# The first mixer's per-head norm weight moves from GpSimd into the copies of the turned rows, and the last memory pair's value products move inside the first unit of the output product

## The chip, the cores and the metric

The program runs as one launch on one core of a Trainium2 chip. The metric is the device time of that launch in microseconds (us), lower is better. The profiled execution is one of those launches, recorded by the hardware profiler; its span runs from the first to the last instruction.

## What is computed

Two decoder blocks in a row over 256 tokens of width 1024, all in float32. The change touches only the first mixer of the first block: differential attention with six heads and a small attention over a memory with four heads of width 64, which share one output product.

```python
def rms_norm(x, g):
    y = xf * lax.rsqrt(jnp.mean(xf * xf, axis=-1, keepdims=True) + EPS)
    return (y * g.astype(F32)).astype(x.dtype)

    # diff_attention: o has shape (B, S, 6 heads, 128)
    a = (p[:, :, 0] - lam * p[:, :, 1]).astype(v.dtype)
    o = rms_norm(o, subln_g) * (1.0 - lam_init)        # subln_g: 128 weights, the same for every head

    # diff_attention_mixer
    o = diff_attention(...)                            # 768 columns: k blocks 0 to 5 of 128
    om = memory_attention(...)                         # 256 columns: k blocks 6 and 7
    return jnp.concatenate([o, om], axis=-1) @ w_out
```

The weight `subln_g` (the program's input `a_subln`) multiplies column d of every head, whatever the token. Once the rows of `mix` are turned, so that columns lie across the partitions, it is one number per partition.

## The kernel before

The rows of the mixer's result lie in `mix` (128 partitions of tokens, two token tiles, 1024 columns). Every large product is made of float32 split into a high and a low part: weights come from HBM in units of 1 MB through a ring of six raw buffers, ACT rounds a unit to `w_hi` (`split_hi`, L1062), DVE subtracts to get `w_lo` (`split_lo`, L1693), and PE multiplies hi by hi (L2824), lo by hi (L2825) and hi by low weights (L2832). One unit of the output product is 2 token tiles x 4 k blocks x 3 = 24 matmuls of 512 columns. The left operand is split in the same way: PE turns a pair of k blocks of `mix` into a PSUM bank (`turn_pair`, L2880), ACT copies it to `hT_hi` (L1290) and DVE subtracts that copy from the bank to get `hT_lo` (L2074).

Each engine's work is written out by hand as a program of its own; a wait on a semaphore holds everything that is written after it on that engine.

**The attention loop.** Items 0 to 5 are the differential heads, items 6 and 7 are two pairs of memory heads. For each head DVE takes the maxima of the scores, ACT the exponentials, and DVE mixes the two maps: a reciprocal (L1796), a tiny `scalar_tensor_tensor` on 128 x 2 (L1798), and two larger ones (L1804). PE turns the mixed map (L2928), ACT copies it (L1184), PE multiplies by the values (L2938), and DVE's `value_out` copies the values into `mix` (L1812) and sums their squares (L1815). In round n DVE does `mixed(n)`, the maxima of item n + 2, and `value_out(n - 1)`. A memory pair's `value_out` is a reciprocal (L1822) and a multiplication (L1825).

**The norm weight.** GpSimd waits for `value_out` of each head and multiplies that head's 128 columns of `mix` in both token tiles by the weight, which lies as a row in every partition of `gain`:

```python
for i in range(DA_HEADS):
    pool.wait_ge(*at(f"diff{i}", "out"))
    o = mix[:, :, i * P:(i + 1) * P]
    pool.tensor_tensor(o, o, gain[:, 0, 0:P]...broadcast_to([P, TILES, P]), ALU.mult)   # L930
```

Behind the last head DVE makes the heads' factors (L2057, L2059, with ACT's square root L1189 between them and the reciprocal L2062) and multiplies `mix` by them, two heads at a time (L2069), each time after a wait for GpSimd's two products.

**The way into the output product.** PE does the value products of item 6, turns pairs 0 and 1 of `mix`, does the value products of item 7, waits for `hT_lo` of pair 1, and begins unit 0 of `a_out`. Between the first token tile's hi products and the second's a function given as `inner` turns pairs 2 and 3. Pair 3 is the memory part, so its turn waits for `value_out` of item 7. DVE does `value_out(6)`, `hT_lo` of pairs 0 and 1, `value_out(7)`, `split_lo` of unit 0, `hT_lo` of pairs 2 and 3. When item 7 is out, GpSimd also begins the loads of `w_ada` (L692 to L701), which feed additions that DVE spreads over the dense stage.

**The prologue.** GpSimd's queue issues the six column loads of other norm weights (`load_column`, L885, 4 bytes per partition and k block) and then nine small loads; SP's queue loads the large weights.

Of the kernel before, what the change touches and what calls it, by code (L numbers as in the profile page):

```python
# [28 lines left out]
P = 128  # L29
# [128 lines left out]
def program(nc, A, consts, buckets, out, semaphores, numbers, known, stages, capacity):  # L158
# [17 lines left out]
    with ctx:  # L176
# [115 lines left out]
        class Ring:  # L292
# [3 lines left out]
            def __init__(self, name, first=0, credit=0):  # L296
# [13 lines left out]
        loaded = {n: semaphore(f"in_{n}") for n in  # L310
                  ("con", "ident", "x", "mem", "lam", "rel", "lb", "router", "c", "wgate", "wrank", "chunks", "bgate", "bias0", "bias1", "first column", "columns", "late columns")}
        rel_stored = semaphore("rel_stored")
# [553 lines left out]
        def _(pool):  # L866
# [4 lines left out]
            def load_gain():  # L871

                n = uses[0]
                name = GAINS[n]
                src = A[name]
                if len(src.shape) == 2:
                    src = src[0]
                if n >= 2:
                    pool.wait_ge(*at("gain used", n - 2))
                pool.dma_start(gain[:, n % 2, 0:src.shape[0]], src.partition_broadcast(P)).then_inc(gain_in[n % 2], 16)  # L880
                uses[0] += 1
# [12 lines left out]
            for n in range(1, len(GAIN_COLS)):  # L894
                load_column(n, loaded["columns"])

            relx, onehot, relout = rel_places()
# [18 lines left out]
            if have("diff"):  # L916
                load_gain()
            if have("experts"):
# [3 lines left out]
                for e, again in [(e, 1) for e in range(EXPERTS)] + [(LAST, 0)]:  # L922
                    pool.dma_start(y_place(e, again).rearrange("p (a d) -> p a d", a=4),
                                   y_zero[:, :].unsqueeze(1).broadcast_to([P, 4, 256])).then_inc(y_cleared, 16)
            if have("diff"):
                pool.wait_ge(gain_in[0], 16)
                for i in range(DA_HEADS):
                    pool.wait_ge(*at(f"diff{i}", "out"))
                    o = mix[:, :, i * P:(i + 1) * P]
                    pool.tensor_tensor(o, o, gain[:, 0, 0:P].unsqueeze(1).broadcast_to([P, TILES, P]), ALU.mult)\  # L930
                        .then_inc(S("diff", "weighted", i), 1)
            if have("hgrn"):
# [11 lines left out]
            if have("route"):  # L944
                load_gain()
                pool.wait_ge(gain_in[0], 32)
                pool.wait_ge(*at("b_out", "added", 1))
                for t in range(TILES):
                    o = pool.tensor_tensor(mix[:, t, :], x[:, t, :], gain[:, 0, :], ALU.mult)
                o.then_inc(S("moe", "gained"), 1)  # L950
                S.also("gain used", 2)
                pool.wait_ge(*at("norm_moe", "h"))
                pool.dma_start(h_dram.rearrange("(t p) d -> p t d", p=P), y_rows[:, :, :]).then_inc(h_stored, 16)
# [95 lines left out]
        def _(act):  # L1049
# [235 lines left out]
            if have("a_out"):  # L1285
                S.stage("a_out")

                def mix_hi(n):
                    act.wait_ge(*at("mix_a", "turned", n))
                    act.activation(flat(hT_hi[:, 2 * n:2 * n + 2, :]), bank[6 + n % 2][:, :], ACT.Copy).then_inc(S("mix_a", "hi", n), 1)  # L1290

                act.wait_ge(ring.used, G["a_out"])
                for n in range(2):
                    mix_hi(n)
                split_hi(ring, G["a_out"] + 1, 0)
                for n in range(2, 4):
                    mix_hi(n)
                product("a_out", None)
# [380 lines left out]
        def _(dve):  # L1679
# [16 lines left out]
            def gain_row(n, width=D):  # L1696
                dve.wait_ge(gain_in[n % 2], 16 * (n // 2 + 1))
                return gain[:, n % 2, 0:width]
# [336 lines left out]
            if have("diff"):  # L2035
# [28 lines left out]
                for h in range(0, DA_HEADS, 2):  # L2064
                    for i in range(h, h + 2):
                        dve.wait_ge(*at("diff", "weighted", i))
                    o = mix[:, :, h * P:(h + 2) * P].rearrange("p t (h d) -> p t h d", d=P)
                    r = headsq[:, 2 * h:2 * h + 4].rearrange("p (h t) -> p t h", t=TILES)
                    dve.tensor_tensor(o, o, r.unsqueeze(3).broadcast_to([P, TILES, 2, P]), ALU.mult).then_inc(S("diff", "normed", h // 2), 1)  # L2069
                S.also("gain used", 0)  # L2070

                def mix_lo(n):
                    dve.wait_ge(*at("mix_a", "hi", n))
                    dve.tensor_tensor(flat(hT_lo[:, 2 * n:2 * n + 2, :]), bank[6 + n % 2][:, :],  # L2074
                                      f32(flat(hT_hi[:, 2 * n:2 * n + 2, :])), ALU.subtract).then_inc(S("mix_a", "taken", n), 1)

                value_out(a_items[DA_HEADS])
                for n in range(2):
                    mix_lo(n)
                value_out(a_items[DA_HEADS + 1])  # L2080
                S.also("mix_a")
            if have("a_out"):
                S.stage("a_out")
                split_lo(ring, G["a_out"], 0)
                for n in range(2, 4):
# [723 lines left out]
        def _(pe):  # L2809
# [305 lines left out]
            if have("a_out"):  # L3115
# [8 lines left out]

                def turn_second_half():
                    for n in range(2, 4):
                        turn_mix(n)

                for n in range(2):
                    turn_mix(n)  # L3130
                value_products(a_items[N - 1], None)
                pe.wait_ge(*at(a_items[N - 2].tag, "out"))
# [569 lines left out]
```

## Time and profile before

| what | us |
|---|---|
| median of 3 runs | 1809.1 |
| lowest and highest of them | 1804.7 and 1809.47 |
| the profiled execution | 1804.82 |
| its span | 1803.0 |
| around the span (difference of the two) | 1.8 |
| PE busy in the span | 1756.3 (97%) |
| DVE busy | 1410.2 (78%) |
| ACT busy | 1115.3 (62%) |
| GpSimd (POOL) busy | 133.6 (7%) |

Busy time overlaps between engines. PE is TensorE's matmuls, PEld its weight loads, which run beside the matmuls. An engine whose share is small can still decide the time where others wait for it, so the place of a wait counts for more than the shares. In the rows "idle before" stands in square brackets with the instruction that ended it.

### The profile page before, as it was taken

How to read it: one execution, taken by the hardware profiler on the slowest of the kernel's cores; microseconds unless marked ns; L12 is line 12 of the kernel's file. 1: busy time of each engine (PE TensorE's matmuls, PEld its weight loads, DVE VectorE, ACT ScalarE, POOL GpSimd, SP SyncE). 2: the span in 40 equal slices, each digit the busy share in tenths (PEclk: the TensorE clock that was granted, in tenths of full speed). 3: DMA queues.
4: the chain of work that ended last, by engine and by line, in shares of the span. 5: the costliest groups of instructions: out<-in, count | busy, mean ns of one | idle time of the engine just before them, and what ended most of it. 6: DMA issues, size and time to landing. Idle time of an engine off the chain costs nothing.

```text
span 1803.0 us, 22296 instructions
## 1 busy us (share of the span) xinstructions
PE 1756.3 (97%) x8389; PEld 1437.0 (80%) x8400; DVE 1410.2 (78%) x1217; ACT 1115.3 (62%) x1026; POOL 133.6 (7%) x162
## 2 busy tenths in 40 slices
PE   8989999999999999999999999999999989999998
PEld 6867888788768888888888888888888867878886
DVE  5567778767778888888888888888888877475556
ACT  6664444453467777777777777777777766543333
POOL 3020111022130000000000000000002010000000
PEclk9999999999999999999999999999999999999999
DMA  9637899653269999999999999999999985535550
GB/s 318 209 128 249 307 320 329 228 178 117 84 235 382 379 383 386 373 386 383 383 382 379 374 391 377 376 378 381 376 375 386 394 294 184 150 122 197 187 187 24
DMA packets 237421, 525.96 MB, mean 292 GB/s; under 512 B 17066, under 2 KB 40810, under 8 KB 237184
## 3 DMA queue, kind: packets, MB, share of 16 engines
q1 hardware_dynamic: 223376, 477.23, 73.4%
q0 software_dynamic: 13936, 47.32, 7.8%
q8 instruction: 64, 1.05, 0.2%
q14 instruction: 45, 0.37, 0.1%
HBM read 513.95 MB, written 10.53 MB: 291 GB/s over the span
## 4 chain that ended last, share of the span: by engine, by line
PE 90%; DVE 5%; ACT 2%; DMA 1%; issue 1%; SPq 0%; DVEq 0%; ACTq 0%
PE bank L2824 27%; PE bank L2825 27%; PE bank L2832 27%; PE bank L3280 1%; DVE w_lo L1693 1%; PE bank L2976 1%; ACT w_hi L1062 1%; DMA raw<-in_a_w_mem_kv 1%; DMA raw<-in_moe_w_down 1%; PE bank L2880 1%; PE bank L2938 1%; PE bank L2887 1%; PE bank L3639 0%; PE bank L2905 0%; PE bank L3314 0%
## 5 line engine op out<-in xcount | busy, mean ns | idle before, releaser
L1693 DVE TENSOR_TENSOR w_lo<-raw,w_hi 128x2048 fp32r<-128x2048 f32 x453 | 1040.3, 2299 | 212.5 <-ACT w_hi L1062 201.1
L1062 ACT ACTIVATE w_hi<-raw 128x2048 fp32r<-128x2048 f32 x453 | 867.4, 1916 | 471.3 <-PE bank L2825 343.8
L2824 PE MATMUL bank<-w_hi,slot_hi 128*128 128x512 f32 x896 | 355.2, 396 | 0.9 <-DVE slot_lo L2359 0.9
L2825 PE MATMUL bank<-w_hi,slot_lo 128*128 128x512 f32 x896 | 349.3, 390 | 0.0
L2824 PE MATMUL bank<-w_hi,hT_hi 128*128 128x512 f32 (+1 forms) x704 | 277.5, 395 | 7.1 <-DVE hT_lo L1758 2.5
L2825 PE MATMUL bank<-w_hi,hT_lo 128*128 128x512 f32 (+1 forms) x704 | 272.7, 388 | 0.0
L2832 PE MATMUL bank<-w_lo,slot_hi 128*128 128x512 f32 x896 | 240.7, 390 | 1.9 <-DVE w_lo L1693 1.9
L2832 PEld LDWEIGHTS bank<-w_lo,slot_hi 128*128 128x128 f32 x896 | 167.7, 188 | 39.3 <-DVE w_lo L1693 4.3
L2824 PEld LDWEIGHTS bank<-w_hi,slot_hi 128*128 128x128 f32 x896 | 168.3, 188 | 34.4 <-DVE slot_lo L2359 1.1
L2825 PEld LDWEIGHTS bank<-w_hi,slot_lo 128*128 128x128 f32 x896 | 168.4, 188 | 33.2
L2832 PE MATMUL bank<-w_lo,hT_hi 128*128 128x512 f32 (+1 forms) x704 | 173.5, 388 | 0.0
L2824 PE MATMUL bank<-w_hi,e_hid_hi 128*128 128x512 f32 x440 | 171.3, 389 | 0.0
L2825 PE MATMUL bank<-w_hi,e_hid_lo 128*128 128x512 f32 x440 | 171.2, 389 | 0.0
L2824 PEld LDWEIGHTS bank<-w_hi,hT_hi 128*128 128x128 f32 x704 | 132.5, 188 | 39.0 <-issue 4.6
L2825 PEld LDWEIGHTS bank<-w_hi,hT_lo 128*128 128x128 f32 x704 | 132.6, 188 | 25.7
L2832 PEld LDWEIGHTS bank<-w_lo,hT_hi 128*128 128x128 f32 x704 | 130.5, 188 | 27.0 <-DVE w_lo L1693 0.4
L2832 PE MATMUL bank<-w_lo,e_hid_hi 128*128 128x512 f32 x440 | 117.6, 389 | 0.0
L2832 PEld LDWEIGHTS bank<-w_lo,e_hid_hi 128*128 128x128 f32 x440 | 82.6, 188 | 17.2
L2825 PEld LDWEIGHTS bank<-w_hi,e_hid_lo 128*128 128x128 f32 x440 | 82.6, 188 | 17.1
L2824 PEld LDWEIGHTS bank<-w_hi,e_hid_hi 128*128 128x128 f32 x440 | 82.6, 188 | 17.1
L2824 PE MATMUL bank<-w_hi,hid_hi 128*128 128x512 f32 x208 | 82.1, 395 | 0.9 <-DVE hid_lo L1946 0.9
L2825 PE MATMUL bank<-w_hi,hid_lo 128*128 128x512 f32 x208 | 81.9, 394 | 0.0
(430 smaller groups left out, 1442.5 us busy)
## 6 DMA issues: line engine op xcount, KB each, us to landing
raw<-in_moe_w_gate_up SPq DMA_DIRECT2D x448, 512.0 KB, 5.8
raw<-in_moe_w_down SPq DMA_DIRECT2D x224, 512.0 KB, 5.8
raw<-in_w_ff SPq DMA_DIRECT2D x64, 512.0 KB, 4.4
work<-in_w_ada POOLq DMA_DIRECT2D x48, 512.0 KB, 5.5
raw<-in_dense_w_gate_up SPq DMA_DIRECT2D x44, 512.0 KB, 5.4
raw<-in_b_w_in SPq DMA_DIRECT2D x24, 512.0 KB, 5.0
raw<-in_w_in SPq DMA_DIRECT2D x24, 512.0 KB, 4.7
raw<-in_dense_w_down SPq DMA_DIRECT2D x22, 512.0 KB, 4.7
```

The costliest lines, as they stand in the source:

```text
L1062: act.activation(w_hi[:, g % SPLIT, 0:n], raw[:, g % RING, 0:n], ACT.Copy).then_inc(R.hi, 1)
L1693: dve.tensor_tensor(w_lo[:, g % SPLIT, 0:n], raw[:, g % RING, 0:n], f32(w_hi[:, g % SPLIT, 0:n]), ALU.subtract).then_inc(R.lo, 1)
L2824: pe.matmul(out_, hi, w_hi[:, s, c:c + w], start=(start and n == 0), stop=False, skip_group_check=True)
L2825: mm = pe.matmul(out_, lo, w_hi[:, s, c:c + w], start=False, stop=False, skip_group_check=True)
L2832: mm = pe.matmul(out_, hi, w_lo[:, s, c:c + w], start=False, stop=(stop and n == len(terms) - 1), skip_group_check=True)
L2880: mm = pe.transpose(bank[b][:, i * P:(i + 1) * P], src[:, t, k * P:(k + 1) * P], ident)
L2887: pe.matmul(bank[b][:, :], zero[:, :], con[:, 0:SEQ].bitcast(BF16), start=True, stop=True, skip_group_check=True)
L2938: mm = pe.matmul(it.values[:, c:c + it.dv], w, v, start=(n == 0), stop=(n == len(terms) - 1))
L2976: mm = pe.matmul(d.level_place(level, n), dk[r, h // d.per, t * P:(t + 1) * P], dq[r, h // d.per, t * width:(t + 1) * width], start=True, ...
L3280: mm = pe.transpose(bank[2 * p][:, k * P:(k + 1) * P], e_hid[:, k * P:(k + 1) * P], ident)
```

## The change

- GpSimd's six multiplications are gone, with DVE's waits for them. Its load of the weight as a row is gone as well; a counter keeps the buffers' order, and the third weight row is loaded without a wait.
- A new load on GpSimd's queue in the prologue puts the weight as a column, one number per partition, into `even[:, 0:1]`.
- ACT's copies of pairs 0 to 2 take the column as their scale. DVE's low parts of those pairs become `scalar_tensor_tensor` with the column as scalar. Pair 3, the memory part, stays as it was.
- PE's value products of item 7 move from ahead of unit 0 into `inner`, ahead of the turns of pairs 2 and 3. DVE's `split_lo` of unit 0 moves ahead of `value_out(7)`.

```diff
-                if n >= 2:
+                if n >= 3:
                     pool.wait_ge(*at("gain used", n - 2))
...
             for n in range(1, len(GAIN_COLS)):
                 load_column(n, loaded["columns"])
+            pool.dma_start(even[:, 0:1], A["a_subln"].rearrange("l p -> p l"), allow_slow_non_contiguous=True).then_inc(loaded["head column"], 16)
...
             if have("diff"):
-                load_gain()
+                uses[0] += 1
...
-            if have("diff"):
-                pool.wait_ge(gain_in[0], 16)
-                for i in range(DA_HEADS):
-                    pool.wait_ge(*at(f"diff{i}", "out"))
-                    o = mix[:, :, i * P:(i + 1) * P]
-                    pool.tensor_tensor(o, o, gain[:, 0, 0:P].unsqueeze(1).broadcast_to([P, TILES, P]), ALU.mult)\
-                        .then_inc(S("diff", "weighted", i), 1)
...
-                    act.activation(flat(hT_hi[:, 2 * n:2 * n + 2, :]), bank[6 + n % 2][:, :], ACT.Copy).then_inc(S("mix_a", "hi", n), 1)
-
+                    act.activation(flat(hT_hi[:, 2 * n:2 * n + 2, :]), bank[6 + n % 2][:, :], ACT.Copy,
+                                   scale=even[:, 0:1] if 2 * n < DA_HEADS else 1.0).then_inc(S("mix_a", "hi", n), 1)
+
+                act.wait_ge(loaded["head column"], 16)
...
-                    for i in range(h, h + 2):
-                        dve.wait_ge(*at("diff", "weighted", i))
...
+                dve.wait_ge(loaded["head column"], 16)
...
-                    dve.tensor_tensor(flat(hT_lo[:, 2 * n:2 * n + 2, :]), bank[6 + n % 2][:, :],
-                                      f32(flat(hT_hi[:, 2 * n:2 * n + 2, :])), ALU.subtract).then_inc(S("mix_a", "taken", n), 1)
+                    lo, hi = flat(hT_lo[:, 2 * n:2 * n + 2, :]), f32(flat(hT_hi[:, 2 * n:2 * n + 2, :]))
+                    if 2 * n < DA_HEADS:
+                        o = dve.scalar_tensor_tensor(out=lo, in0=bank[6 + n % 2][:, :], scalar=even[:, 0:1], in1=hi,
+                                                     op0=ALU.mult, op1=ALU.subtract)
+                    else:
+                        o = dve.tensor_tensor(lo, bank[6 + n % 2][:, :], hi, ALU.subtract)
+                    o.then_inc(S("mix_a", "taken", n), 1)
 
                 value_out(a_items[DA_HEADS])
                 for n in range(2):
                     mix_lo(n)
+                split_lo(ring, G["a_out"], 0)
                 value_out(a_items[DA_HEADS + 1])
                 S.also("mix_a")
             if have("a_out"):
                 S.stage("a_out")
-                split_lo(ring, G["a_out"], 0)
...
                 def turn_second_half():
+                    value_products(a_items[N - 1], None)
                     for n in range(2, 4):
                         turn_mix(n)
 
                 for n in range(2):
                     turn_mix(n)
-                value_products(a_items[N - 1], None)
                 pe.wait_ge(*at(a_items[N - 2].tag, "out"))
```

On PE, at the way into the output product, the order before was this (`work` holds ACT's turned copy of the memory maps, `con` the identity; waits name the engine and stage whose semaphore is awaited):

```order
L2938 MATMUL bank<-kv,work 128x64 [waits scalar_diff]
L2938 MATMUL bank<-kv,work 128x64 x7
L2824 MATMUL bank<-w_hi,hT_hi 128x512 [waits vector_diff,hi_ready,block_out]
L2825 MATMUL bank<-w_hi,hT_lo 128x512
L2824 MATMUL bank<-w_hi,hT_hi 128x512
L2825 MATMUL bank<-w_hi,hT_lo 128x512
L2824 MATMUL bank<-w_hi,hT_hi 128x512
L2825 MATMUL bank<-w_hi,hT_lo 128x512
L2824 MATMUL bank<-w_hi,hT_hi 128x512
L2825 MATMUL bank<-w_hi,hT_lo 128x512
L2880 MATMUL bank<-con,mix 128x128 [waits vector_diff,scalar_diff]
L2880 MATMUL bank<-con,mix 128x128 x3
```

and with the change (all lines of this part are one less):

```order
L2823 MATMUL bank<-w_hi,hT_hi 128x512 [waits vector_diff,hi_ready,block_out]
L2824 MATMUL bank<-w_hi,hT_lo 128x512
L2823 MATMUL bank<-w_hi,hT_hi 128x512
L2824 MATMUL bank<-w_hi,hT_lo 128x512
L2823 MATMUL bank<-w_hi,hT_hi 128x512
L2824 MATMUL bank<-w_hi,hT_lo 128x512
L2823 MATMUL bank<-w_hi,hT_hi 128x512
L2824 MATMUL bank<-w_hi,hT_lo 128x512
L2937 MATMUL bank<-kv,work 128x64 [waits scalar_diff]
L2937 MATMUL bank<-kv,work 128x64 x7
L2879 MATMUL bank<-con,mix 128x128 [waits vector_diff,scalar_diff]
L2879 MATMUL bank<-con,mix 128x128 x3
```

The value products of item 7 went behind the eight hi products of the first token tile and ahead of the turns of pairs 2 and 3.

On DVE, at the same place, before:

```order
L2069 TENSOR_TENSOR mix<-mix,headsq 128x2x256 [waits pool_main] x2
L1822 RECIPROCAL sums<-sums 128x4 [waits scalar_diff]
L1825 TENSOR_TENSOR mix<-bank,sums 128x2x2x64 [waits tensor_diff,vector_diff]
L2074 TENSOR_TENSOR hT_lo<-bank,hT_hi 128x512 [waits scalar_a_out] x2
L1822 RECIPROCAL sums<-sums 128x4 [waits scalar_diff]
L1825 TENSOR_TENSOR mix<-bank,sums 128x2x2x64 [waits tensor_a_out,vector_diff]
L1693 TENSOR_TENSOR w_lo<-raw,w_hi 128x2048 [waits unit_used,hi_ready]
L2074 TENSOR_TENSOR hT_lo<-bank,hT_hi 128x512 [waits scalar_a_out] x2
```

and with the change:

```order
L2063 TENSOR_TENSOR mix<-mix,headsq 128x2x256 x2
L1818 RECIPROCAL sums<-sums 128x4 [waits scalar_diff,in_head column]
L1821 TENSOR_TENSOR mix<-bank,sums 128x2x2x64 [waits tensor_diff,vector_diff]
L2070 SCALAR_TENSOR_TENSOR hT_lo<-bank,even,hT_hi 128x512 [waits scalar_a_out] x2
L1689 TENSOR_TENSOR w_lo<-raw,w_hi 128x2048 [waits unit_used,hi_ready]
L1818 RECIPROCAL sums<-sums 128x4 [waits scalar_diff]
L1821 TENSOR_TENSOR mix<-bank,sums 128x2x2x64 [waits tensor_a_out,vector_diff]
L2070 SCALAR_TENSOR_TENSOR hT_lo<-bank,even,hT_hi 128x512 [waits scalar_a_out]
L2073 TENSOR_TENSOR hT_lo<-bank,hT_hi 128x512 [waits scalar_a_out]
```

The waits for GpSimd are gone, unit 0's `w_lo` (L1693 before, L1689 now) stands ahead of item 7's values, and three of the four `hT_lo` have another form.

## Rows read from the trace of the kernel before

**Rows 1.** The page: engine totals over the span, and shares of the chain that ended last.
```profile
PE 1756.3 (97%) x8389; PEld 1437.0 (80%) x8400; DVE 1410.2 (78%) x1217; ACT 1115.3 (62%) x1026; POOL 133.6 (7%) x162
...
PE 90%; DVE 5%; ACT 2%; DMA 1%; issue 1%; SPq 0%; DVEq 0%; ACTq 0%
```

**Rows 2.** Busy time by window: stretch, its length, PE, PEld, DVE, ACT, POOL, granted clock, DMA.
```profile
107.00:124.00 17.00, 13.34 (x91) 8.28 (x89) 15.72 (x61) 12.07 (x42) 3.26 (x5) 1.00 0.56 187
...
132.00:138.00 6.00, 6.00 (x31) 5.02 (x32) 5.44 (x5) 2.91 (x4) 4.19 (x8) 1.00 0.36 121
```

**Rows 3.** Timeline of DVE, tiny products: start, duration, engine, line, operation, tiles.
```profile
104.44 0.22 DVE L1798 SCALAR_TENSOR_TENSOR sums<-sums,neg_lam 128x2 f32<-128x2 f32 x1
...
108.08 0.66 DVE L1798 SCALAR_TENSOR_TENSOR sums<-sums,neg_lam 128x2 f32<-128x2 f32 x1
...
112.16 0.58 DVE L1798 SCALAR_TENSOR_TENSOR sums<-sums,neg_lam 128x2 f32<-128x2 f32 x1
...
116.16 0.59 DVE L1798 SCALAR_TENSOR_TENSOR sums<-sums,neg_lam 128x2 f32<-128x2 f32 x1
...
120.17 0.58 DVE L1798 SCALAR_TENSOR_TENSOR sums<-sums,neg_lam 128x2 f32<-128x2 f32 x1
...
126.74 0.58 DVE L2059 SCALAR_TENSOR_TENSOR headsq<-headsq,sums 128x12 f32<-128x12 f32 x1
```

**Rows 4.** Timeline of GpSimd: first, fourth and last of six weight products, then two issues.
```profile
108.00 0.72 POOL L930 TENSOR_TENSOR mix<-mix,gain 128x256 f32<-128x256 f32 x1 [0.64 <-DVE headsq L1815]
...
120.01 0.72 POOL L930 TENSOR_TENSOR mix<-mix,gain 128x256 f32<-128x256 f32 x1 [3.28 <-DVE headsq L1815]
...
126.58 0.72 POOL L930 TENSOR_TENSOR mix<-mix,gain 128x256 f32<-128x256 f32 x1 [1.84 <-DVE headsq L1815]
...
163.94 0.53 POOL L701 DMA_DIRECT2D work<-in_w_ada  x1 [27.01 <-DVE work L1929]
```

**Rows 5.** Timeline of PE: the wait for a head's mixed map.
```profile
109.58 0.55 PE L2928 MATMUL bank<-con,work 128*128 128x128 f32 x3 [1.03 <-DVE work L1804]
```

**Rows 6.** Timeline of all engines on the way into the output product.
```profile
127.24 2.00 PE L2938 MATMUL bank<-kv,work 128*128 128x64 f32 x16 [1.07 <-ACT work L1182]
...
129.78 1.09 ACT L1290 ACTIVATE hT_hi<-bank 128x512 fp32r<-128x512 f32 x2 [1.24 <-PE bank L2880]
129.85 1.86 PEld L2938 LDWEIGHTS bank<-kv,work 128*128 128x128 f32 x16
...
130.41 1.29 DVE L2074 TENSOR_TENSOR hT_lo<-bank,hT_hi 128x512 fp32r<-128x512 f32 x2
...
131.93 0.19 PEld L2824 LDWEIGHTS bank<-w_hi,hT_hi 128*128 128x128 f32 x1 [0.21 <-DVE sums L1822]
...
131.96 0.42 DVE L1825 TENSOR_TENSOR mix<-bank,sums 128x256 f32<-128x256 f32 x1 [0.18 <-PE bank L2938]
...
133.65 1.02 PEld L2880 LDWEIGHTS bank<-con,mix 128*128 128x128 f32 x8
...
134.64 0.19 PEld L2824 LDWEIGHTS bank<-w_hi,hT_hi 128*128 128x128 f32 x1
```

**Rows 7.** Groups by form, DVE to 145 us: line, form, count, busy us, mean ns.
```profile
L1758 DVE SCALAR_TENSOR_TENSOR hT_lo<-bank,gain_col,hT_hi 128x256 fp32r<-128x256 f32 x24 | 9.9, 476 | 7.2 <-ACT hT_hi L1090 7.2
...
L2074 DVE TENSOR_TENSOR hT_lo<-bank,hT_hi 128x512 fp32r<-128x512 f32 x4 | 2.6, 686 | 0.7 <-ACT hT_hi L1290 0.6
...
L1825 DVE TENSOR_TENSOR mix<-bank,sums 128x256 f32<-128x256 f32 x2 | 0.8, 424 | 0.2 <-PE bank L2938 0.2
```

**Rows 8.** Groups by form, ACT from 90 to 135 us.
```profile
L1290 ACT ACTIVATE hT_hi<-bank 128x512 fp32r<-128x512 f32 x3 | 1.7, 595 | 3.1 <-PE bank L2880 3.1
...
L1127 ACT ACTIVATE proj<-bank,scale_of 128x512 f32<-128x512 f32 x2 | 1.3, 684 | 7.4 <-PE bank L2832 7.4
```

**Rows 9.** Timeline of GpSimd in the prologue: the load nearest to the new one.
```profile
11.58 0.72 POOL L907 DMA_DIRECT2D b_gate<-in_b_gla_gate  x1
...
28.44 0.56 POOL L913 DMA_DIRECT2D con<-in_consts  x1 [14.38 <-ACT kv L1127]
```

**Rows 10.** Busy time by window at the start of the dense stage, columns as in rows 2.
```profile
170.00:172.00 2.00, 0.83 (x4) 0.40 (x4) 1.03 (x3) 1.31 (x4) 0.00 (x0) 1.00 0.70 254
172.00:174.00 2.00, 1.28 (x3) 1.06 (x4) 1.85 (x3) 2.00 (x2) 0.00 (x0) 0.71 0.66 268
174.00:176.00 2.00, 2.00 (x6) 1.55 (x5) 1.93 (x1) 0.04 (x1) 0.53 (x1) 0.50 0.32 59
176.00:180.00 4.00, 4.00 (x18) 3.27 (x18) 2.84 (x3) 1.74 (x1) 1.06 (x2) 0.97 0.80 253
```

More of the change, by code:

```diff
@@ L310, in program @@
         loaded = {n: semaphore(f"in_{n}") for n in
-                  ("con", "ident", "x", "mem", "lam", "rel", "lb", "router", "c", "wgate", "wrank", "chunks", "bgate", "bias0", "bias1", "first column", "columns", "late columns")}
+                  ("con", "ident", "x", "mem", "lam", "rel", "lb", "router", "c", "wgate", "wrank", "chunks", "bgate", "bias0", "bias1", "first column", "columns", "head column", "late columns")}
         rel_stored = semaphore("rel_stored")
@@ L945, in _ @@
                 load_gain()
-                pool.wait_ge(gain_in[0], 32)
+                pool.wait_ge(gain_in[0], 16)
                 pool.wait_ge(*at("b_out", "added", 1))
@@ L1696, in gain_row @@
             def gain_row(n, width=D):
-                dve.wait_ge(gain_in[n % 2], 16 * (n // 2 + 1))
+                dve.wait_ge(gain_in[n % 2], 16 * ((n + 1) // 2))
                 return gain[:, n % 2, 0:width]
@@ L2069, in _ @@
                     dve.tensor_tensor(o, o, r.unsqueeze(3).broadcast_to([P, TILES, 2, P]), ALU.mult).then_inc(S("diff", "normed", h // 2), 1)
-                S.also("gain used", 0)
+                dve.wait_ge(loaded["head column"], 16)
                 def mix_lo(n):
                     dve.wait_ge(*at("mix_a", "hi", n))
-                    dve.tensor_tensor(flat(hT_lo[:, 2 * n:2 * n + 2, :]), bank[6 + n % 2][:, :],
-                                      f32(flat(hT_hi[:, 2 * n:2 * n + 2, :])), ALU.subtract).then_inc(S("mix_a", "taken", n), 1)
+                    lo, hi = flat(hT_lo[:, 2 * n:2 * n + 2, :]), f32(flat(hT_hi[:, 2 * n:2 * n + 2, :]))
[5 more added lines that the diff above has]
+                    o.then_inc(S("mix_a", "taken", n), 1)
                 value_out(a_items[DA_HEADS])
```

## The prediction

> **What bounds the kernel now.** I read the page first. PE is busy 97% of the span and holds 90% of the chain that ended last [rows 1], so nearly everywhere a microsecond of PE work costs a microsecond, and nearly nothing done by DVE, ACT or GpSimd costs anything. The question is whether the edited stretch, 100 to 135 us, is one of the exceptions. The view by windows says yes: from 107 to 124 us PE is busy 13.34 of 17.00 us while DVE is busy 15.72 [rows 2]. From 132 us on PE is full again. So the loop over the heads is DVE's, and the output product behind it is PE's. A saving on DVE counts in the loop and nowhere behind it; an instruction added to PE counts behind it and not in the loop.
>
> Then I read the timeline engine by engine. In the loop the reader should look at the tiny product L1798. On 128 x 2 numbers it takes 0.22 us in the first round shown and 0.66, 0.58, 0.59 and 0.58 us in the next four [rows 3]. Each slow one begins 0.08 to 0.16 us behind a GpSimd weight product and ends with it: GpSimd's runs from 108.00 to 108.72, DVE's from 108.08 to 108.74; GpSimd's from 120.01 to 120.73, DVE's from 120.17 to 120.75. The same is seen on L2059, 126.74 to 127.32 beside 126.58 to 127.30 [rows 3, 4]. PE waits 1.03 us for the mixed map that follows [rows 5]. So GpSimd's work, meant to be free, seems to hold DVE on the path.
>
> **Part one, GpSimd's products go.** Four L1798 fall to the 0.22 us of the undisturbed one: 0.44 + 0.36 + 0.37 + 0.36 = 1.53 us off the loop. Other work of a round has room: PE waits for it as shown, and a round's four idle matmuls on PE are there only to fill. L2059 falls too, by 0.36 us, but I cost it at nothing: its reader on ACT stands behind two copies, and PE turns pair 0 only when item 6's values end at 129.24 [rows 6], with DVE's factors applied before that. Gain: **-1.53**.
>
> The rows show overlap, not cause. The Trainium skill, page SBUF — State Buffer, section Who interferes with whom, gives the cause: DVE and GpSimd share one pair of ports as an exclusive lock, and a DVE instruction with two SBUF inputs contends with a GpSimd instruction that reads SBUF. By that rule the stall leaves with GpSimd's product and the sum is as here. If 0.58 us were what L1798 costs in that place anyway, the sum would be 1.53 us higher; that is a rival below. The trace agrees with the rule five times of five.
>
> **Part two, the column inside the copies.** A PSUM copy of 512 columns on ACT takes 595 ns without a column and 684 ns with one [rows 8], so each copy is 0.09 us longer. For DVE's new form the nearest rows are 476 ns for `scalar_tensor_tensor` on 256 columns and 424 ns for a two-input product on 256 [rows 7]: 0.05 us more, whatever the width, so about 0.74 us in place of 0.686. On the path stand ACT's first copy, then the two low parts, the second of which now waits for ACT's second copy: 129.78 + two copies 1.27 = 131.05, then about 0.1 of hand-over and overlap and 0.74 gives 131.9 in place of 131.70. Bounds 0.1 (only one step shows) and 0.3 (every step adds). I take **+0.20**. Pair 2 is turned inside unit 0 and its parts are needed only for unit 1, some 4 us later; its extra cost is covered by the products of unit 0.
>
> **Part three, item 7's values.** Before, the 16 weight loads of these products took 1.86 us from 129.85 to 131.71, between the turns and unit 0. The low part of pair 1 was ready at 131.70 and unit 0 began at 131.93 [rows 6]. So they lay wholly in a wait: they cost nothing where they were. Taken out, the wait stays, and unit 0 begins 0.05 to 0.23 us behind the low part. Gain 0 to 0.18, I take **-0.10**. Inside unit 0 PE has nothing to wait for, so all **+1.86** counts. Then comes a new wait: pair 3's turn needs `value_out(7)`. From the first load of these products to the start of its multiplication were 129.85 to 131.96, 2.11 us, plus 0.42 for it and 0.05 of signal = 2.58 us; the products and pair 2's turn (half of the 1.02 in the row) fill 2.37 [rows 6]. **+0.21**, between 0 and 0.5. `split_lo` of unit 0, 2.3 us on DVE ahead of `value_out(7)`, is done before the values are: DVE starts it when PE may start unit 0, and PE needs 1.72 us of products and 1.86 us of values first. Behind the waiting turn on PE stand the second tile's products; ACT and DVE wait for pair 3 but have until unit 1.
>
> **Part four, loads.** The new column load has 128 pieces; the nearest row is a column load twice as large, 0.72 us of GpSimd's queue [rows 9]. What stands behind it on that queue is shifted by at most that, and the queue then sits idle 14.38 us before its next wait ends. The pieces also pass beside the first weight units, for which ACT waits. Bounds 0 and 0.7, I take **+0.1**, as few pieces beside 1 MB. The dropped row load had no one waiting. The loads of `w_ada` begin some 2.5 us later, because item 7 is out later; GpSimd then waits 27.01 us for DVE to use them [rows 4], which covers it. The weight row of the expert stage now loads without a wait, in a buffer that has long been free.
>
> Sum: -1.53 + 0.20 - 0.10 + 1.86 + 0.21 + 0.10 = **+0.74 us**. The profiled execution took 1804.82 us (span 1803.0 and 1.8 around it), so I forecast 1805.6 us. The three runs shown lie at 1804.7, 1809.1 and 1809.47: that execution stands with the lowest, 4.3 us below the median. A median of the changed kernel may fall in either place.
>
> **Rivals.**
> - *TensorE's clock falls* (slower). With item 7's values gone, PE idles about 1.7 us between the turns and unit 0, where it was busy. At the dense stage PE was busy 0.83 of 2 us, and then the granted clock fell to 0.71 and 0.50, the lower of the two levels, and was back by 180 us [rows 10]. Low time there: 0.58 x 2 + 2 + 0.06 x 4 = 3.4 us, half of it lost = 1.7 us. Against: the waits of about 1 us in each round left the clock at 1.00, and nearly 3 us of work stand just before this one. It would give 0.74 + 1.7 = +2.4, 1807.3 us. It passes 0.3% only if the clock stays low for over 9 us. Chance 0.10.
> - *The loop does not shorten* (slower). L1798 keeps its 0.58 us, or ACT's exponentials, next in line with 12.07 of 17 us, set the rounds. Then 0.74 + 1.53 = +2.3, 1807.1 us. Chance 0.10.
> - *The values stay covered* (faster). If unit 0 hides them, as when the narrow products (64 columns) slip beside wide ones, the 1.86 and 0.21 go: -1.3, 1803.5 us. Against: their weight loads run one behind the other and PE is full from 132 us [rows 2, 6]. Chance 0.08.
> - *Forecast*: 0.70. The last 0.02 is for anything else.
>
> **How the numbers follow.** A measurement of this kernel tells no more than about 0.3% from no change, which is 5.4 us. Every case, the clock one too, lies inside it: from -1.3 to +2.4 us. What is left outside is the medians falling in different places of a spread of 4.8 us together with a case, and something I do not see: faster by over 0.3% 0.04, within 0.3% 0.90, slower by over 0.3% 0.06. The range starts at the fast rival, 1803.5, and reaches 1811.0: the slow place of the runs, 1809.5, plus the forecast and part of a slower case.
>
> **What would show it.** Right: all L1798 of the loop at 0.22 us; rounds of 3.6 us in place of 4.0; unit 0 of `a_out` beginning near 130.5 in place of 131.93, with PE idle about 1.7 us before it; 16 narrow products of 1.9 us between its two tiles and a wait of about 0.2 us before pair 3's turn; the second tile's products beginning near 135.3 in place of 134.64; clock at 1.00 throughout. Wrong: L1798 still at 0.58, a clock below 1.00 between 130 and 140 us, or unit 0 beginning later than 131. The forecast fails as a whole if the second tile begins under 133.6 or over 137, or if the difference comes from a stretch outside 100 to 140 us.

## The result, and the profile after

| | before | changed |
|---|---|---|
| median of 20 runs each, us | 1807.99 | 1810.87 |
| lowest and highest, us | 1804.7 and 1811.91 | 1806.67 and 1815.96 |
| profiled execution, us | 1804.82 | 1810.57 |
| its span, us | 1803.0 | 1808.7 |
| its mean granted clock | 0.997 | 0.994 |

The ratio is 1.0017, interval [1.001, 1.0024]: slower, by less than 0.3%. The forecast was 1805.6, the range 1803.5 to 1811.0. The 20 runs of before also show that its profiled execution lay among its lowest.

The page of the changed kernel, engine totals and shares of the chain that ended last:

```profile
PE 1759.5 (97%) x8389; PEld 1439.3 (80%) x8400; DVE 1408.9 (78%) x1217; ACT 1115.5 (62%) x1026; POOL 127.4 (7%) x156
...
PE 91%; DVE 5%; ACT 2%; issue 1%; DMA 1%; DVEq 0%; SPq 0%; ACTq 0%
```

Against [rows 1] GpSimd has six instructions fewer and 6.2 us less; PE has the same number of matmuls and 3.2 us more busy time, as the same work at a lower clock would have. Totals say no more.

The timeline of DVE in the changed kernel: the first maxima of the loop, then the first and the last of its tiny products in the stretch of [rows 3]:

```profile
103.71 0.29 DVE L1783 CUSTOM_DVE_ANT_0 work<-bank,work 128x128 f32<-128x128 f32 x1 [8.46 <-PE bank L2916]
...
107.04 0.22 DVE L1794 SCALAR_TENSOR_TENSOR sums<-sums,neg_lam 128x2 f32<-128x2 f32 x1
...
121.60 0.22 DVE L1794 SCALAR_TENSOR_TENSOR sums<-sums,neg_lam 128x2 f32<-128x2 f32 x1
```

All five take 0.22 us. Four rounds lie between these two, (121.60 - 107.04) / 4 = 3.64 us each; in [rows 3] the last four are 4.0 us apart. But the first maxima come at 103.71, and before they came at 101.11:

```profile
101.11 0.29 DVE L1787 CUSTOM_DVE_ANT_0 work<-bank,work 128x128 f32<-128x128 f32 x1 [8.42 <-PE bank L2917]
```

2.60 us are lost ahead of all that was changed except the loads. All later times are therefore counted from this instruction. The way into the output product, all engines, changed kernel:

```profile
130.87 1.26 ACT L1284 ACTIVATE hT_hi<-bank,even 128x512 fp32r<-128x512 f32 x2 [1.54 <-PE bank L2879]
131.59 1.41 DVE L2070 SCALAR_TENSOR_TENSOR hT_lo<-bank,even,hT_hi 128x512 fp32r<-128x512 f32 x2 [0.50 <-ACT hT_hi L1284]
...
133.26 0.77 PE L2823 MATMUL bank<-w_hi,hT_hi 128*128 128x512 f32 x1 [2.07 <-DVE hT_lo L2070]
133.39 0.34 PEld L2824 LDWEIGHTS bank<-w_hi,hT_lo 128*128 128x128 f32 x1
...
136.38 2.06 PEld L2937 LDWEIGHTS bank<-kv,work 128*128 128x128 f32 x16
...
138.31 0.48 PEld L2879 LDWEIGHTS bank<-con,mix 128*128 128x128 f32 x4
...
139.22 0.63 PE L2879 MATMUL bank<-con,mix 128*128 128x128 f32 x4 [0.19 <-issue]
139.57 0.19 PEld L2823 LDWEIGHTS bank<-w_hi,hT_hi 128*128 128x128 f32 x1
```

Unit 0's first load is at 133.23, 29.52 us from the first maxima (131.93 - 101.11 = 30.82 before), and the second tile's at 139.57, 35.86 us (134.64 - 101.11 = 33.53 before). Between the two the eight hi products take from 133.23 to 136.38 = 3.15 us, against 1.72 before [rows 6]: their weight loads last 0.33 in place of 0.19. The windows say why. For the changed kernel, in the prologue and here (stretch, length, PE, PEld, DVE, ACT, POOL, granted clock, DMA share, GB/s):

```profile
12.00:14.00 2.00, 0.00 (x0) 0.00 (x0) 0.00 (x0) 1.50 (x1) 2.00 (x4) 0.92 0.94 261
14.00:16.00 2.00, 1.45 (x4) 1.19 (x5) 1.56 (x1) 1.86 (x5) 0.62 (x1) 0.50 1.08 288
16.00:18.00 2.00, 2.00 (x6) 1.61 (x5) 2.00 (x5) 1.03 (x1) 0.00 (x0) 0.50 1.06 257
18.00:20.00 2.00, 2.00 (x6) 1.52 (x6) 1.39 (x2) 1.92 (x3) 0.00 (x0) 0.50 1.12 225
...
132.00:134.00 2.00, 0.74 (x2) 0.68 (x3) 2.00 (x3) 1.93 (x2) 0.00 (x0) 0.78 0.01 4
134.00:136.00 2.00, 2.00 (x7) 1.54 (x6) 1.29 (x2) 0.00 (x0) 0.00 (x0) 0.50 0.00 0
136.00:138.00 2.00, 2.00 (x16) 1.87 (x14) 0.00 (x0) 0.00 (x0) 0.00 (x0) 0.86 0.79 217
```

and for the kernel before, in the prologue:

```profile
14.00:16.00 2.00, 1.89 (x8) 1.61 (x9) 2.00 (x1) 1.42 (x4) 0.06 (x1) 1.00 1.02 281
16.00:18.00 2.00, 2.00 (x10) 1.64 (x9) 1.86 (x5) 0.37 (x1) 0.00 (x0) 1.00 1.15 242
```

So in this execution TensorE stood at the lower of its two levels (1.2 and 2.4 GHz) twice where before it stood at the higher: at 14 us, behind a wait of PE for the first weights, and at 134 us, behind the 2.07 us in which the values of item 7 used to run. The questions for the runs: does the change cause either, what is it worth without them, and which part is worth what.

### The profile page after: what moved, and what is told of

It reads as the page before. It is cut to its first block, busy times and chain, and to the rows that moved or that the text cites. A ratio compares the mean times of both kernels' runs of the same rounds, so it can differ in the third digit from the quotient of the medians.

```text
span 1808.7 us, 22287 instructions
## 1 busy us (share of the span) xinstructions
PE 1759.5 (97%) x8389; PEld 1439.3 (80%) x8400; DVE 1408.9 (78%) x1217; ACT 1115.5 (62%) x1026; POOL 127.4 (7%) x156
## 4 chain that ended last, share of the span: by engine, by line
PE 91%; DVE 5%; ACT 2%; issue 1%; DMA 1%; DVEq 0%; SPq 0%; ACTq 0%
PE bank L2823 28%; PE bank L2824 28%; PE bank L2831 27%; PE bank L3279 1%; DVE w_lo L1689 1%; PE bank L2975 1%; ACT w_hi L1056 1%; PE bank L2879 1%; DMA raw<-in_a_w_mem_kv 1%; PE bank L2937 1%; PE bank L2886 1%; PE bank L3638 0%; PE bank L2904 0%; PE bank L3313 0%; PE bank L3519 0%
## 5 line engine op out<-in xcount | busy, mean ns | idle before, releaser
L1689 DVE TENSOR_TENSOR w_lo<-raw,w_hi 128x2048 fp32r<-128x2048 f32 x453 | 1040.5, 2300 | 212.3 <-ACT w_hi L1056 200.8
```

The source lines that it names most:

```text
L1689: dve.tensor_tensor(w_lo[:, g % SPLIT, 0:n], raw[:, g % RING, 0:n], f32(w_hi[:, g % SPLIT, 0:n]), ALU.subtract).then_inc(R.lo, 1)
```

## Experiments

Each timed kernel has 11 or 12 runs beside runs of before on the same chip (33 for the first four, 35 for the next four, 23 for e11 and e12). "Second tile" is the distance in its profiled execution from the first maxima to the second tile's first load, and in brackets what it is above before's 33.53. e9, e10 and e13 to e18 are single profiled executions, and decide nothing by their times.

| run | median | mean | ratio to before | second tile |
|---|---|---|---|---|
| e1 values back | 1806.13 | 1805.91 | 0.9987 [0.9978, 0.9996] | 32.26 (-1.27) |
| e2 gap filled | 1808.21 | 1808.48 | 1.0002 [0.9993, 1.0011] | 34.34 (+0.81) |
| e3 move alone | 1810.72 | 1810.69 | 1.0014 [1.0005, 1.0024] | 35.65 (+2.12) |
| e4 column late | 1808.82 | 1809.02 | 1.0007 [0.9998, 1.0016] | 34.33 (+0.80) |
| e5 changed again | 1808.01 | 1809.01 | 1.0002 [0.9991, 1.0014] | 35.77 (+2.24) |
| e6 back and late | 1806.43 | 1806.11 | 0.9989 [0.9981, 0.9998] | 32.24 (-1.29) |
| e7 more fillers | 1804.73 | 1805.49 | 0.9984 [0.9974, 0.9994] | 32.23 (-1.30) |
| e8 column in before | 1807.80 | 1808.07 | 0.9999 [0.999, 1.0009] | 33.51 (-0.02) |
| e11 changed, both fills | 1806.44 | 1806.50 | 0.9989 [0.998, 0.9999] | 35.23 (+1.70) |
| e12 before, more fillers | 1806.82 | 1807.07 | 0.9995 [0.9985, 1.0005] | 33.53 (0.00) |

**The move undone (e1) and the move alone (e3).** In e1, on the changed kernel (DVE's two lines likewise back in their old order):

```diff
                 def turn_second_half():
-                    value_products(a_items[N - 1], None)
                     for n in range(2, 4):
                         turn_mix(n)
...
                     turn_mix(n)
+                value_products(a_items[N - 1], None)
```

e3 is the same edit with the signs turned, on the kernel before.

> The changed kernel with item 7's value products back ahead of unit 0 on PE, and unit 0's split_lo back behind value_out(7) on DVE. Theory (the move costs, the column pays): the loop keeps its 1.5 us, unit 0 begins about 1.3 us earlier than in the kernel before when counted from the first maxima of the loop, the second tile's turns follow at once, the granted clock stays 1.00 from 124 to 145 us; about 3.6 us faster than the changed kernel, 1.3 us faster than before (ratio 0.999). Rival (the prologue's new load is what costs): it stays about 2 to 3 us slower than before, as the changed kernel is, with the clock low at 12 to 22 us.

> The kernel before with the move alone (value products of item 7 inside unit 0, split_lo of unit 0 ahead of value_out(7)); GpSimd still multiplies by the weight. Theory: from the first maxima to the second tile's products 2.1 us more for the values and the wait and 1.5 us more for the clock, so 3.5 us slower than before (ratio 1.002), the clock low near 132 to 137 us. Rival (the move is free and the column costs): the same as before within 0.5 us.

The two medians lie on opposite sides of before, in the same batch: 1806.13 and 1810.72 against 1807.92. The distances give the parts: column without the move -1.27, move without the column +2.12. Together +0.85, and the whole change measures +0.80 to +0.81 where the clock holds (e2, e4): the parts add. e1's clock in the prologue had fallen too (0.50 from 14 to 20 us, first maxima at 103.61), so its gain is not the prologue's. Its mean lies 2.3 us below before, 1.0 more than the stretch gives; e3's lies 2.5 above, not the 3.5 expected. That the values cost nothing where they were is seen most directly in PEld's timeline of e6, which is e1 with the column's load later:

```profile
128.41 1.87 PEld L2937 LDWEIGHTS bank<-kv,work 128*128 128x128 f32 x16
130.72 0.19 PEld L2823 LDWEIGHTS bank<-w_hi,hT_hi 128*128 128x128 f32 x1 [0.44 <-DVE sums L1818]
...
132.46 1.02 PEld L2879 LDWEIGHTS bank<-con,mix 128*128 128x128 f32 x8
133.44 0.19 PEld L2823 LDWEIGHTS bank<-w_hi,hT_hi 128*128 128x128 f32 x1
```

Its first maxima are at 101.20, so unit 0 begins 29.52 us behind them, with 1.87 us of values ahead of it; in the changed kernel, with none, it is 29.52 too. e3's one profiled execution has the same kind of gap (PE idle 1.84 us) with the clock at 1.00, where the low clock was expected, so the move does not always bring it; and it has the low clock in the prologue, though it has no column load.

**The gap filled (e2).** Seven idle matmuls of 512 columns ahead of unit 0:

```diff
                 for n in range(2):
                     turn_mix(n)
+                run_idle(7, 1)
```

> The changed kernel with seven idle matmuls of 512 columns (into a bank that nobody uses then) in the gap between the turns of pairs 0 and 1 and unit 0. Theory (the clock falls because of the gap): clock 1.00 from 124 to 145 us, unit 0 begins at the same distance behind the loop as in the changed kernel, its eight hi products take 1.8 us in place of 3.1, and the kernel is 1.5 us faster than the changed one, 0.8 us slower than before. Rival (the clock falls there for another reason, as the narrow work before it): the clock falls as before and the time stays at that of the changed kernel.

The clock stayed at 1.00 from 122 to 144 us and the second tile came at +0.81. The mean is 1808.48 against 1810.94 for the changed kernel in its own batch, but e5, the same kernel as the changed one with other neighbours in time, has 1809.01, so the 2.5 us are not all the filler's. The clock in the trace decides little either: it also held in most executions without the filler, as shown below.

**The column's load (e4, e8).** In e4 the load is issued later, behind the store of the relative bias rows (`rel_rows`), at 38.44 us; in e8 it is added to the kernel before, where nothing reads it.

> The changed kernel with the column's load issued behind the store of the rel rows (near 37 us), where the row load was, instead of ahead of nine loads in the prologue. Theory (the prologue's fall of the clock is chance, as the spread of the kernel before shows it too): median within 0.5 us of the changed kernel. Rival (the load makes the first weight unit land later and PE's idle longer, so the clock falls at 12 to 22 us in more executions): 1 to 2.6 us faster than the changed kernel, and the spread of its times reaches the lowest ones more often.

> The kernel before with the column's load added in the prologue at the place of the change, used by nobody. If the load costs by itself (its pieces pass beside the first weight units, so PE waits longer and the clock falls more often): 0.5 to 1.5 us slower than before. If not: within 0.3 us of before. The span alone cannot tell, only the medians.

e8 has before's time, 0.9999 [0.999, 1.0009], and its first maxima at 100.64, earlier than before's 101.11: the load costs nothing that can be measured. e4's median lies 2 us below the changed kernel's 1810.87, as its rival said, but 0.8 above that of e5, the same changed kernel on another chip: this comparison decides nothing. Its clock fell in the prologue all the same (0.56 from 14 to 16 us), with the load gone from there. e4 has the gap of 2.07 us unfilled, and the clock at 1.00 in it.

**The changed kernel again (e5, and four single executions e13 to e16), the one before again (e17, e18).** No edit but blank lines.

> The changed kernel itself once more, beside the next three on one chip, since the first comparison of it was on another chip than the run with the late column. Theory (0.8 us of mechanism, the clock low in the gap in some executions at 1.5 us, and 0 to 1 us from the column's load in the prologue): 2 to 3 us slower than before, ratio 1.0010 to 1.0018. From the first maxima of the loop to the second tile's products either 34.3 us (clock 1.00 in the gap) or 35.9 us (clock fallen).

> The changed kernel, a further look for where the clock falls. Theory (the gap lets the clock fall in about half of the executions): of four such looks one to three show it below 1.00 between 130 and 138 us, and those have 35.8 us from the first maxima to the second tile's products, the others 34.3. Rival (the fall there was chance on one chip): none of the four.

e5 was expected 2 to 3 us slower than before, and was not: its mean is 0.7 above, its median 0.1 below. Its 12 runs lie in two groups, eight at 1806.2 to 1808.2 at a mean clock of 0.995 to 0.997, and four at 1811.4 to 1812.7 at 0.992 to 0.994. Its profiled execution was of the second, with the clock low in both places (0.69 and 0.50 from 132 to 136 us). The four single executions took 1806.79, 1807.43, 1808.36 and 1806.42 us. PE in e13, and its windows:

```profile
14.27 0.47 PE L2823 MATMUL bank<-w_hi,hT_hi 128*128 128x512 f32 x1 [3.41 <-ACT w_hi L1056]
...
130.17 0.47 PE L2823 MATMUL bank<-w_hi,hT_hi 128*128 128x512 f32 x1 [2.07 <-DVE hT_lo L2070]
```

```profile
130.00:132.00 2.00, 1.83 (x8) 1.58 (x9) 2.00 (x1) 0.84 (x1) 0.00 (x0) 1.00 0.00 0
132.00:134.00 2.00, 2.00 (x20) 1.96 (x19) 0.20 (x2) 0.00 (x0) 0.00 (x0) 1.00 0.36 45
134.00:136.00 2.00, 1.81 (x13) 1.43 (x12) 1.26 (x3) 1.28 (x2) 1.16 (x3) 1.00 0.99 401
```

The same idle time of 2.07 us to the hundredth, and no fall; 3.41 us in the prologue, longer than the 3.14 after which the clock fell, and none there. Over the six traces of the changed kernel (its own, e5, e13 to e16) the gap brought the lower clock in two, and in none of e3 and e4. None of the four single executions had the fall, which is what the rival said; but e5 had it on the same chip as they, so it is not a matter of one chip. No trace without the gap fell between 132 and 138 us, but with two falls in eight traces that have it against none in twelve that do not, the gap as the cause is likely and not shown (e11, whose gap is filled, fell ahead of the place). The price is the second tile at 35.86 and 35.77 in the two, 34.34 to 34.36 in the other four: 1.5 us. In the prologue the clock fell in four of the six (first maxima at 102.2 to 103.7, against 100.6 and 100.8 in the other two), and in one of three traces of before: e17's stood at 0.50 from 16 to 18 us, with its first maxima at 102.36. The other traces tell more of whether the load has a part in it. With 24 idle matmuls in the prologue, the clock fell there in six of nine traces that have the early load and in five of eight that have not, so the load makes no difference that shows. e17 and e18 had the clock at 1.00 from 122 to 144 us, and their second tile at 33.54 and 33.55.

The clock fell elsewhere too, so two places are not the whole of it: near 170 us in all 20 traces, and near 1480 us in 10 of them. In e5:

```profile
1488.00:1492.00 4.00, 3.35 (x16) 3.35 (x17) 3.50 (x9) 1.97 (x3) 1.13 (x2) 0.50 1.04 241
1492.00:1496.00 4.00, 4.00 (x14) 2.42 (x13) 3.90 (x5) 0.44 (x1) 0.00 (x0) 0.66 0.35 131
```

**The best version (e6, e7), and the fillers alone (e11, e12).** e7 is e1 with the column's load late and 42 in place of 24 of the narrow idle matmuls that PE does while it waits for the first weights; e6 is without these; e12 is the kernel before with them; e11 is the changed kernel with them and e2's seven.

```diff
-                for _ in range(24):
+                for _ in range(42):
```

> The column in the copies, the value products ahead of unit 0, split_lo behind value_out(7), and the column's load behind the store of the rel rows. If the load in the prologue costs about 1 us in the median: 2 to 2.5 us faster than before, against 1.3 for the version with the early load. If it costs nothing: 1.3 us faster than before. From the first maxima to the second tile's products 32.3 us in either case.

> The same with 42 in place of 24 idle matmuls in the prologue, which fill part of PE's wait for the first weight unit. Theory (the spread of every version, the kernel before too, comes from the clock falling in that wait): clock 1.00 from 10 to 22 us, the first maxima at 101 to 101.5 us, median 1.5 to 2 us below the version with 24 and a spread under 3 us in place of 5 to 7. Rival (the spread comes from the transfers, and the clock is only a companion): the same median and spread, since the first unit lands no earlier.

> The changed kernel with 42 in place of 24 idle matmuls in the prologue and with seven in the gap ahead of unit 0: both places where its clock was seen to fall are filled. Theory (beside the clock the change costs 0.8 us): from the first maxima to the second tile's products 34.3 us, clock 1.00 before 170 us, and 0.8 us slower than the next kernel, the one before with the same 42 fillers. Rival (the move costs nothing but the clock): the same as the next kernel, or faster by the loop's 1.5 us.

> The kernel before with 42 idle matmuls in the prologue. If the fall in the prologue makes up most of the spread of its times (1804.3 to 1812.8): a median 1 to 2 us below the kernel before and a spread under 4 us. If its clock also falls elsewhere, as its mean granted clock hints (0.9946 over 33 executions, against 0.9952 for the version with the values back): under 1 us faster, with a spread above 4 us.

e7 is the fastest of all, 1804.73 against 1808.10 for before in its batch and 1808.01 for the changed kernel: the median is 3.4 us below before, the mean 2.8. The fillers' own part is open: e7 lies 0.6 us below e6 in the mean and e12 1.2 below its before, each with a standard error of about 0.7. The clock held in the prologue in all three traces with 42 idle matmuls, against 6 of 17 with 24; but the spreads of e7 and e12 are 6.8 and 5.0 us, not under 3 and 4 as expected, so the prologue is not all that makes the spread. e11 was to lie 0.8 us above e12 if the clock were all the rest; it lies 0.6 below, with a standard error of about 0.7 for the difference, which decides nothing. Its profiled execution tells something all the same. The gap ahead of unit 0 was filled, and the clock fell before it; the last wait of PE ahead of the fall is that of 1.06 us before item 6's values, which the other traces have too without a fall (windows of e11):

```profile
126.00:128.00 2.00, 2.00 (x19) 2.00 (x19) 1.97 (x5) 0.42 (x1) 0.00 (x0) 0.89 0.00 0
128.00:130.00 2.00, 2.00 (x8) 1.11 (x8) 1.34 (x3) 1.82 (x3) 0.00 (x0) 0.50 0.02 4
```

**Does GpSimd hold DVE (e9, e10)?** Both are e6 with one GpSimd instruction behind each head that nothing needs. In e9 it reads two stretches of an SBUF tile and writes a third, in e10 it only writes and lasts about as long:

```diff
+                    pool.wait_ge(*at(f"diff{i}", "out"))
+                    pool.tensor_tensor(gain[:, 0, 0:256], gain[:, 0, 256:512], gain[:, 0, 512:768], ALU.mult)
```

and in e10 `pool.memset(gain[:, 0, 0:768], 1.0)` in place of the product.

> The column version (value products back, late load) in which GpSimd, behind each head's value_out, multiplies two unrelated stretches of a free buffer, 128 x 256 with two inputs, as long as its weight product was. Nobody waits for it. Shared port theory (a DVE instruction with two SBUF inputs is held by a GpSimd instruction that reads SBUF): the tiny products of the loop go from 0.22 back to about 0.58 us and end with GpSimd's, rounds of 4.0 us. Rival (the stall came from the tile that both used, or from DVE's own place in the loop): 0.22 us, rounds of 3.64.

> The same with a memset of 128 x 768 in that place, which only writes. If only GpSimd's reads hold a DVE product with two SBUF inputs: 0.22 us and rounds of 3.64 although GpSimd is busy about as long. If any GpSimd work holds it: longer than 0.5 us wherever the two overlap.

GpSimd and DVE in e9:

```profile
113.27 0.72 POOL L931 TENSOR_TENSOR gain<-gain 128x256 f32<-128x256 f32 x1 [2.83 <-DVE headsq L1818]
113.35 0.65 DVE L1801 SCALAR_TENSOR_TENSOR sums<-sums,neg_lam 128x2 f32<-128x2 f32 x1
117.33 0.73 POOL L931 TENSOR_TENSOR gain<-gain 128x256 f32<-128x256 f32 x1 [3.35 <-DVE headsq L1818]
```

and in e10:

```profile
112.27 0.74 POOL L931 MEMSET gain<- 128x768 f32 x1 [2.49 <-DVE headsq L1818]
112.39 0.22 DVE L1801 SCALAR_TENSOR_TENSOR sums<-sums,neg_lam 128x2 f32<-128x2 f32 x1
115.92 0.74 POOL L931 MEMSET gain<- 128x768 f32 x1 [2.91 <-DVE headsq L1818]
```

The tiny product ends with the instruction that reads (113.35 + 0.65 = 114.00 against 113.99) and passes beside the one that writes. In e9 the last three of five took 0.65 us (the first two came before GpSimd's first product at 109.57), in e10 all five 0.22. Rounds are 4.06 us (117.33 - 113.27) in e9, and 3.65 in e10, and the second tile comes at 34.08 and 32.34: the stall is on the path. GpSimd's tile has no data in common with DVE's, so the cause is not a dependence but the access. This is the rule of the Trainium skill, page SBUF — State Buffer, section Who interferes with whom, with both of its halves: the runs agree.

## Why the prediction was right and wrong

**Part one, GpSimd's products go: right.** Forecast -1.53. From the first maxima to item 5's value copy were 125.41 - 101.11 = 24.30 us before:

```profile
125.41 0.42 DVE L1812 COPY mix<-bank 128x256 f32<-128x256 f32 x1 [1.47 <-PE bank L2938]
```

and 126.47 - 103.71 = 22.76 in the changed kernel:

```profile
126.47 0.42 DVE L1808 COPY mix<-bank 128x256 f32<-128x256 f32 x1 [1.47 <-PE bank L2937]
```

The difference is -1.54. Reading the overlap of two timelines as a lock was sound, and e9 and e10 make it shown. The rival that the loop does not shorten falls.

**Part two, the column in the copies: right in kind, near in size.** Forecast +0.20. The two copies on ACT now take 1.26 in place of 1.09, the two low parts on DVE 1.41 in place of 1.29 [rows 6], and DVE waits 0.50 us between. Unit 0 came 1.30 us earlier (29.52 for 30.82) of the loop's 1.54, so the column costs 0.24.

**Part three, item 7's values: right.** The start was to gain 0.10; e6 against the changed kernel shows nothing (29.52 both), and e3 against before neither (30.81 and 30.82). In the changed kernel unit 0's first load still came 0.23 us behind the low part (131.59 + 1.41 = 133.00, then 133.23), as before, at the upper end of the 0.05 to 0.23 allowed for. The work and its wait were to add 1.86 + 0.21 = 2.07 between unit 0 and the second tile, 2.71 + 2.07 = 4.78. In e13 it is 34.34 - 29.53 = 4.81. Of these the wait is as forecast (0.19 on PE behind pair 2's turn). PE's gap ahead of unit 0, put at 1.7 us, was 2.07. The rival that unit 0 hides the values falls: PE did them one behind another.

**Part four, loads: right that it is next to nothing.** It stood at +0.10. The new issue shifts GpSimd's queue by 0.56 us (`b_gate` at 12.14 in place of the 11.58 of [rows 9]), and e8 finds no time in it.

The sum without the loads was +0.64 us; where the clock holds, six traces (e2, e4, e13 to e16) give +0.80 to +0.83, and e1 with e3, as two parts, +0.85.

**The number set on it: wrong.** "The profiled execution took 1804.82 us [...], so I forecast 1805.6 us." That execution was near the lowest of its kernel. The median of 20 runs is 1807.99, and of 35 and 33 others 1808.10 and 1807.92. The same sum from there is 1808.7. The text itself noted that the execution stood 4.3 us below the median shown, and let the sum stand there, so that a change summed up as slower was given a time below every median of before. The profile carried the sign of it: its mean granted clock was 0.997, and the 91 timed runs of before beside e1 to e12 have 0.9946 in the mean. Over those runs a mean clock lower by 0.001 goes with about 1.5 us more. Of the 5.3 us between forecast and result, 3.2 are this base. The other 2.1 are the difference itself: +0.74 was forecast, and the medians lie 2.9 us apart.

**The rival of the clock: it happens, in part of the executions.** It was given one chance in ten, as something that happens or doesn't. It happened in two of six traces, at 1.5 us where 1.7 was forecast, so by the traces it adds some 0.5 us to a mean. With it the change is worth about +1.3. All 32 timed runs of the changed kernel (20 and e5's 12) have a mean of 1810.22, the 55 of before beside them 1808.23: +2.0, with a standard error of about 0.5, made of +2.8 in the first comparison and +0.7 in e5's. The 0.7 us left are not explained. The prologue's clock does not explain them, since it falls about as often without the early load. It is also doubtful that the clock carries as much as 0.5: the mean granted clock of the 32 runs is 0.9945, that of the 91 of before 0.9946. At the lower level PE's work takes nearly twice as long (3.15 us for 1.72), so 0.001 of mean clock is about 1.8 us of 1809 (an estimate), and the clock as a whole makes about 0.2 us of the 2.0, give or take 0.4. The same reckoning does explain e1 and e6: their clock is 0.9952, 0.0006 above before, about 1.0 us on top of the 1.3 of the stretch, and their means lie 2.3 and 2.2 below before. Behind the second tile's first load all 20 traces need between 1668.1 and 1671.9 us, in no order by kernel, so single traces can't place the rest.

**The signs of being wrong.** Three of those named came: the clock below 1.00 between 130 and 140 us, unit 0 later than 131 (133.23), and 2.60 us of the difference outside 100 to 140 us. The second tile at 139.57 is beyond the limit of 137 by which the forecast fails as a whole; counted from the first maxima of before it would be 136.97. The limits were set in absolute times, which the prologue moves: the first maxima lie between 100.40 and 103.92 in the 20 traces.

So the change joins a part that gains 1.3 us with a part that costs 2.1 and opens a gap of 2 us on TensorE: +0.8 is shown, and what else makes up the +2.0 stays open. The first part alone is e1.

## What to carry to other kernels

An instruction that sits wholly in a wait of its engine is free; before it is moved into the next full stretch, look at what the wait ends with, for if it does not end earlier, the whole instruction is added. A sum of 1 us is set on the median of the runs and not on the execution that the profiler happened to record, and its mean granted clock beside that of the timed runs tells which kind of execution that was. Where GpSimd works beside a DVE that sets the time, let it only write SBUF, or give its work to a copy that is done anyway.

## What the runs showed of the hardware that was not expected

- After the same idle time of TensorE, 2.07 us, with the same work ahead of it, the granted clock fell to 0.50 in two executions and stayed at 1.00 in four. It stayed after 3.41 us in one prologue and fell after 1.81 in another (e17), and fell in e11 behind nothing longer than a wait of 1.06 us. A single trace without the fall does not show that a gap is harmless, nor one with it that it is the cause of a median.
- Filling one gap does not keep the clock up: in e11 it fell ahead of the filled gap.
- A column as the scale costs an ACT copy of 512 columns 0.09 us (685 ns in place of 598, mean in the changed kernel). The Trainium skill, page ScalarE: Activation LUTs, section What ACT_TABLE_LOAD costs, gives about 93 ns for each such operand; the rows, with 87 ns, agree. On DVE the form with the column costs 0.06 us more on 512 columns (1.41 for two in place of 1.29).
